# One custom VectorE operation for mask, scale and running maximum in the attention of a two-layer diffusion step

## The chip, the cores and the metric

The kernel runs on one core of a Trainium2 chip. The metric is the time on the device in microseconds; lower is better. The profile is of one execution on that core, taken by the hardware profiler; its times are microseconds from the first instruction.

## The reference: what is computed

The program is one inference step of a two-layer backbone for 128 context tokens and 512 latent tokens of width 1024. Layer 0 mixes tokens with a gated linear recurrence, layer 1 with attention; behind each comes a retrieval over 16384 small experts (PEER). The change touches only the attention of layer 1: 16 query heads, 4 key/value heads of width 64, a window of 128 latent tokens to each side, all 128 cached context keys, and a sink logit for each head that takes part in the softmax but has no value.

```
s_loc = einsum('bqkgd,bskd->bkgqs', qb, kb) * ATTN_SCALE
s_loc = where(valid, s_loc, NEG_INF)
s_ctx = einsum('bqkgd,bskd->bkgqs', qb, k_ctx) * ATTN_SCALE
p_loc, p_ctx = softmax over [s_loc, s_ctx, sink], sink column dropped
o = einsum(p_loc, vb) + einsum(p_ctx, v_ctx)
```

## The kernel before

The stages run one behind the other: recurrence, its output projection, PEER of layer 0, projections for the attention, the attention itself (`attention`, from L1674), its output projection, PEER of layer 1. Each stage is a block with a program for each engine, and the next stage's block begins when all engines have left the one before.

In the attention the work is cut into four rounds r (two head pairs p, twice each), and a round into 20 units v. A unit is one head on one tile of 128 queries: `units` runs over two query columns c, five token tiles b (tile 0 is the context, 1 to 4 the latent tokens) and two heads h. A unit looks at 1 tile of 128 keys for b = 0, 3 for b = 1 and b = 4, and 4 for b = 2 and b = 3: its scores are 128 x 128, 128 x 384 or 128 x 512. A round thus has 4 units with 1 key tile, 8 with 3 and 8 with 4, or 60 key tiles.

Each engine walks the units in a fixed order, some of them behind others (a software pipeline written out by hand):

- TensorE, iteration v: `score(v)` (L1734, L1736, L1738: q times keys into one of four PSUM banks), `turn(v-3)` (L1746: transposes of the normalised scores), `output(v-4)` (L1756: transposed scores against values, summed for both heads in PSUM).
- ScalarE, iteration v: `move(v-3)` (L1790: transposed scores from PSUM to SBUF), then `exps(v)` (L1781: exponential of the scores with the negated maximum as bias and a row sum; L1783: exponential of the sink). At a round's start it copies two query columns (L1793), which lets TensorE begin the round.
- VectorE, `step(v)` has two halves for different units. First half, unit v: scale and mask out of PSUM (L1820), maximum along the row (L1831), larger of it and the sink, negated (L1834). Second half, unit u = v-2, whose exponentials are there: row sum plus sink term (L1826), reciprocal (L1829), normalisation of the scores (L1837). The operations of the two halves are interleaved, with a drain wherever one needs the result of another. At the end of a column c, `out` copies the output from PSUM (L1846).

Semaphores count units: `sf` scores there, `mr` maximum there (ScalarE may take the exponential, TensorE may reuse the score bank), `er` exponentials there, `wr` scores normalised, `tf` transposed, `tr` moved, `of` output added, `orr` output copied. `step` raises both `mr` and `wr` at its very end:

```
if first:
    dve.sem_inc(mr, 1)
if second:
    dve.sem_inc(wr, 1)
```

The four rounds are two loops of two iterations (`eng.Fori(0, 2)` in `runs`, for p = 0 and 1), so the round number is a register on every engine, and semaphore thresholds and some addresses are worked out from it.

The same kernel has a custom VectorE operation of the kind that the change uses in PEER's gather (L791): product of two 128 x 1024 tensors of 4-byte floats with a sum along the row.

Of the kernel before, what the change touches and what calls it, by code (L numbers as in the profile page):

```python
# [8 lines left out]
P = 128  # L9
# [7 lines left out]
AH, AKV, HD = 16, 4, 64  # L17
# [7 lines left out]
SCALE = HD ** -0.5  # L25
# [9 lines left out]
ALU = mybir.AluOpType  # L35
ACT = mybir.ActivationFunctionType
AX = mybir.AxisListType.X
ds = bass.ds
# [1635 lines left out]
def attention(nc, cst, a, zT, ktp, vp, yT):  # L1674
# [11 lines left out]
    with nc.cleanup_on_exit(), ExitStack() as ctx:  # L1686
        sb = lambda n, s, d=F32: ctx.enter_context(nc.sbuf_tensor(n, s, d))
        sem = lambda n: nc.alloc_semaphore(n)
        mask = sb("at_mask", [P, 3, 4 * P])
        sink = sb("at_sink", [P, AH])  # L1690
        qs = [sb(f"at_qs{s}", [P, T]) for s in range(2)]
        ss = [sb(f"at_s{i}", [P, 4 * P]) for i in range(4)]
        pt = [sb(f"at_pt{i}", [P, 4, P]) for i in range(2)]
        nm, den, es = sb("at_nm", [P, NU]), sb("at_den", [P, NU]), sb("at_es", [P, NU])
        mx = sb("at_mx", [P, NU])
        psS = [ctx.enter_context(nc.psum_tensor(f"at_psS{i}", [P, 4 * P], F32)) for i in range(4)]
        psT = [ctx.enter_context(nc.psum_tensor(f"at_psT{i}", [P, 4, P], F32)) for i in range(2)]
        psO = ctx.enter_context(nc.psum_tensor("at_psO", [P, 2 * BANK], F32))
        c_in = sem("at_c_in")
        qr = sem("at_qr")  # L1700
        sf = sem("at_sf")
        mr = sem("at_mr")
# [5 lines left out]
        orr = sem("at_or")  # L1708
        block = ctx.enter_context(nc.Block())

        def runs(eng, one):

            for p in range(NKV):
                with eng.Fori(0, 2) as i:
                    one(p, i + 2 * p)

        @block.sync
        def _(sp):
# [4 lines left out]
        def _(pe):  # L1723
# [42 lines left out]
                    if v >= 4:  # L1766
                        output(v - 4)

            runs(pe, one)

        @block.scalar
        def _(act):
            act.sem_inc(tr, 2)
            act.wait_ge(c_in, 32)

            def one(p, r):
                def exps(v):
                    c, b, h = units[v]
                    w = P * len(keys(b))
                    act.wait_ge(mr, NU * r + v + 5)  # L1780
                    nc.scalar.activation(ss[v % 4][:, 0:w], ss[v % 4][:, 0:w], ACT.Exp, bias=nm[:, v:v + 1],  # L1781
                                         accum_out=den[:, v:v + 1])
                    nc.scalar.activation(es[:, v:v + 1], sink[:, ds(4 * r + 2 * c + h, 1)], ACT.Exp, bias=nm[:, v:v + 1])  # L1783
                    act.drain().then_inc(er, 1)

                def move(v):
                    n = len(keys(units[v][1]))
                    act.wait_ge(tf, NU * r + v + 5)
                    act.wait_ge(of, NU * r + v + 1)
                    nc.scalar.activation(pt[v % 2][:, 0:n, :], psT[v % 2][:, 0:n, :], ACT.Copy).then_inc(tr, 1)  # L1790

                for c in range(2):
                    nc.scalar.activation(qs[c][:], zT[:, ds(2 * r + c, 1), :].rearrange("p o t -> p (o t)"), ACT.Copy)  # L1793
                act.drain().then_inc(qr, 1)
                for v in range(NU + 3):
                    if v >= 3:
                        move(v - 3)
                    if v < NU:
                        exps(v)

            runs(act, one)

        @block.vector
        def _(dve):
            dve.sem_inc(mr, 4)
            dve.sem_inc(orr, 1)
            dve.wait_ge(c_in, 32)

            def one(p, r):
                def step(v):  # L1810


                    first, second = v < NU, v >= 2
                    if first:
                        c, b, h = units[v]
                        w = P * len(keys(b))
                        m = mask[:, 1, 0:w] if b == 0 else mask[:, KIND[b], 0:w]
                        dve.wait_ge(sf, NU * r + v + 1)
                        dve.wait_ge(tf, NU * r + v + 1)
                        nc.vector.scalar_tensor_tensor(ss[v % 4][:, 0:w], psS[v % 4][:, 0:w], SCALE, m,  # L1820
                                                       op0=ALU.mult, op1=ALU.add)
                    if second:
                        u = v - 2
                        wu = P * len(keys(units[u][1]))
                        dve.wait_ge(er, NU * r + u + 1)
                        nc.vector.tensor_tensor(den[:, u:u + 1], den[:, u:u + 1], es[:, u:u + 1], ALU.add)  # L1826
                    dve.drain()
                    if second:
                        nc.vector.reciprocal(den[:, u:u + 1], den[:, u:u + 1])  # L1829
                    if first:  # L1830
                        nc.vector.tensor_reduce(mx[:, v:v + 1], ss[v % 4][:, 0:w], AX, ALU.max)  # L1831
                    dve.drain()
                    if first:
                        nc.vector.tensor_scalar(nm[:, v:v + 1], mx[:, v:v + 1], sink[:, ds(4 * r + 2 * c + h, 1)],  # L1834
                                                -1.0, ALU.max, ALU.mult)
                    if second:
                        nc.vector.tensor_scalar(ss[u % 4][:, 0:wu], ss[u % 4][:, 0:wu], den[:, u:u + 1], None, ALU.mult)  # L1837
                    dve.drain()
                    if first:
                        dve.sem_inc(mr, 1)  # L1840
                    if second:
                        dve.sem_inc(wr, 1)

                def out(c):
                    dve.wait_ge(of, NU * r + 10 * c + 12)
# [7 lines left out]
                        out(0)  # L1853
                out(1)

            runs(dve, one)


class Const:
# [139 lines left out]
```

## Time and profile before

| what | value |
|---|---|
| time, median of three runs | 4606.69 us (4603.97 to 4630.42) |
| span of the profiled execution | 4616.9 us |
| attention, first mask-and-scale to last output copy | 2657.12 to 2868.68 us |
| TensorE, VectorE, ScalarE busy in round 2 (52.80 us) | 39.60, 37.86, 28.93 us |
| granted TensorE clock in rounds 1 to 4 | 0.93, 0.97, 0.94, 0.97 |

The profiled execution's span lies between the lowest and the highest of the three runs, 10.2 us above their median. The span reaches from the first to the last instruction. Busy time of TensorE is modelled at the ends of matmuls, so two matmuls that stand behind one another overlap in the table. In rows of the timeline the first number is the start, the second the duration, and square brackets hold the idle time of the engine ahead of the row and what ended it.

### The profile page before, as it was taken

The page shows a single profiled execution, that of the slowest core. Times are in us where ns is not written, and L with a number is a line of the kernel's source. Part 1 is how long each engine was busy: PE and PEld are TensorE (multiplying, and loading weights), DVE is VectorE, ACT ScalarE, POOL GpSimd, SP SyncE. Part 2 cuts the span into 40 slices and gives each one's busy share as a digit, 9 for nine tenths or more (in the row PEclk, how much of TensorE's full clock was granted, in tenths as well). Part 3 has the DMA queues.
Part 4 walks back from the last instruction along what each step waited for, and adds up shares of the span by engine and source line. Part 5 has one row for each costly group of instructions (what it writes and reads, how often), then busy time and mean ns, then how long its engine had stood idle before and what let it go on. Part 6 is the DMA issues. An engine that isn't in the chain of part 4 may idle for free. (4 is left out here: it accounts for less than half of the span.)

```text
span 4616.9 us, 55146 instructions
## 1 busy us (share of the span) xinstructions
PE 4106.9 (89%) x19374; PEld 2383.0 (52%) x19374; DVE 3093.6 (67%) x6472; ACT 1007.2 (22%) x1581; POOL 703.9 (15%) x548
## 2 busy tenths in 40 slices
PE   7999999989997779999998877998887779989998
PEld 5776775555554445544444555564454444434443
DVE  1656552577889977766663666368897978756664
ACT  2111110222335431100001154213334441000000
POOL 0000000002221112222220000001221113322220
PEclk9999999999998889999999999999998889999999
DMA  4111132229997889999992100116887889999994
GB/s 152 39 38 40 37 108 79 75 87 381 374 358 296 314 326 385 371 402 399 389 375 69 37 1 20 66 51 244 316 304 292 311 301 397 411 381 385 385 402 177
DMA packets 294118, 1104.90 MB, mean 239 GB/s; under 512 B 30960, under 2 KB 133488, under 8 KB 224880
## 3 DMA queue, kind: packets, MB, share of 16 engines
q0 software_dynamic: 74752, 539.00, 29.3%
q1 hardware_dynamic: 142512, 312.81, 19.2%
q10 hardware_dynamic: 76608, 249.86, 14.1%
q8 instruction: 149, 2.44, 0.2%
q14 instruction: 97, 0.79, 0.0%
HBM read 1007.18 MB, written 94.37 MB: 239 GB/s over the span
## 5 line engine op out<-in xcount | busy, mean ns | idle before, releaser
L779 POOL DMA_INDIRECT room_p<-in_uv,ga_eidx_p x512 | 686.2, 1340 | 3115.2 <-DVEq L806 1961.5
L1339 PE MATMUL ex_psF_p<-ex_vst_p,ex_gh_p 128*128 128x512 f32 x1848 | 816.1, 597 | 25.6 <-DVE ex_gh_p L1415 19.8
L805 DVE SCALAR_TENSOR_TENSOR ga_acc_p<-room_p,ga_ge_p,ga_acc_p 128x1024 f32<-128x1024 f32 x504 | 625.1, 1282 | 21.9 <-issue 1.7
L791 DVE CUSTOM_DVE_ANT_0 room_p<-room_p,hx_p 128x1024 f32<-128x1024 f32 x512 | 605.9, 1219 | 15.5 <-DMA room_p<-in_uv,ga_eidx_p 11.5
L1339 PEld LDWEIGHTS ex_psF_p<-ex_vst_p,ex_gh_p 128*128 128x128 f32 x1848 | 351.8, 192 | 456.3 <-issue 444.8
L1339 PE MATMUL ex_psF_p<-eh_ust_p,ex_gh_p 128*128 128x512 f32 x1224 | 535.2, 596 | 11.9 <-DVE ex_gh_p L1415 11.9
L899 PE MATMUL sl_psH_p<-h_hi_p,eh_uhi_p 128*128 128x384 bf16 x1056 | 352.8, 334 | 86.0 <-DVE eh_ulo_p L865 60.9
L865 DVE TENSOR_TENSOR eh_ulo_p<-eh_ust_p,eh_uhi_p 128x1024 bf16<-128x1024 f32 x256 | 311.1, 1224 | 126.5 <-ACT eh_uhi_p L858 108.8
L1339 PEld LDWEIGHTS ex_psF_p<-eh_ust_p,ex_gh_p 128*128 128x128 f32 x1224 | 233.6, 191 | 308.2 <-issue 308.1
L899 PE MATMUL sl_psH_p<-h_lo_p,eh_uhi_p 128*128 128x384 bf16 x1056 | 352.2, 334 | 0.0
L899 PE MATMUL sl_psH_p<-h_hi_p,eh_ulo_p 128*128 128x384 bf16 x1056 | 351.6, 333 | 0.0
L817 ACT ACTIVATE ga_ge_p<-ga_h_p 128x2 f32<-128x2 f32 x256 | 51.0, 199 | 1277.1 <-PE ex_psF_p L1339 1110.8
L353 PE MATMUL rec_psA<-rec_hT,rec_wst 128*128 128x128 f32 (+1 forms) x1024 | 308.7, 449 | 12.7 <-issue 8.6
L1215 PE MATMUL gt_ps_p<-gt_ohh_p,gt_oh_p 128*128 128x128 bf16 x768 | 183.6, 239 | 135.6 <-DVEq L1198 135.6
L663 PE MATMUL ps_psA_p<-room_p,ps_wst_p 128*128 128x128 f32 (+1 forms) x1024 | 286.5, 439 | 16.3 <-ACTq L137 16.3
L858 ACT ACTIVATE eh_uhi_p<-eh_ust_p 128x1024 bf16<-128x1024 f32 x256 | 269.7, 1055 | 129.8 <-issue 117.0
L1415 DVE TENSOR_TENSOR ex_gh_p<-ex_est_p,ex_gst_p 128x384 f32<-128x384 f32 x204 | 111.4, 559 | 218.0 <-DMA ex_est_p<-hidden 124.8
L1242 ACT ACTIVATE gt_gs_p<-gt_ps_p 128x1024 f32<-128x1024 f32 x96 | 189.3, 1971 | 258.4 <-PE gt_ps_p L1217 258.4
L798 DVE TENSOR_TENSOR ga_ge_p<-ga_ge_p,ga_gsel_p 128x2 f32<-128x2 f32 x256 | 41.2, 161 | 285.5 <-ACT ga_ge_p L817 265.3
L899 PE MATMUL gt_psH_p<-h_hi_p,eh_uhi_p 128*128 128x384 bf16 x576 | 208.0, 361 | 20.3 <-ACT eh_ge_p L887 14.2
L663 PEld LDWEIGHTS ps_psA_p<-room_p,ps_wst_p 128*128 128x128 f32 x1024 | 154.6, 194 | 128.0 <-issue 125.7
L899 PE MATMUL gt_psH_p<-h_lo_p,eh_uhi_p 128*128 128x384 bf16 x576 | 208.2, 361 | 0.0
(252 smaller groups left out, 5815.1 us busy)
## 6 DMA issues: line engine op xcount, KB each, us to landing
eh_ust_p<-in_uT SPq DMA_DIRECT2D x256, 512.0 KB, 8.2
ex_vst_p<-in_uv ACTq DMA_DIRECT2D x154, 512.0 KB, 8.3
eh_ust_p<-in_uv ACTq DMA_DIRECT2D x102, 512.0 KB, 8.5
gates<-gt_gs_p ACTq DMA_DIRECT2D x24, 2048.0 KB, 7.9
ex_gst_p<-gates SPq DMA_DIRECT2D x128, 384.0 KB, 16.2
hidden<-eh_ge_p ACTq DMA_DIRECT2D x204, 192.0 KB, 5.6
ex_est_p<-hidden SPq DMA_DIRECT2D x204, 192.0 KB, 16.2
rec_wst<-in_ada_w SPq DMA_DIRECT2D x48, 512.0 KB, 3.5
```

The source lines that it names most:

```text
L353: last = nc.tensor.matmul(out, lhs, rhs, start=(k == 0), stop=(k == KD - 1))
L663: last = nc.tensor.matmul(psA[s % 2][:, col], wst[s][:, k, :], hT[:, k, tok], start=(k == 0), stop=(k == KD - 1))
L779: self.nc.gpsimd.indirect_dma_start(self.slot[s % self.RING], None, self.uv, bass.IndirectOffsetOnAxis(self.eidx[:, s:s + 1], 0)).then_inc ...
L791: nc.vector.tensor_tensor_reduce(out=row, in0=row, in1=self.hx[:, s // W, :], scale=1.0, scalar=0.0, op0=ALU.mult, op1=ALU.add, accum_out= ...
L805: nc.vector.scalar_tensor_tensor(acc[:], row, self.gw[:, s:s + 1], acc[:], op0=ALU.mult, op1=ALU.add)
L858: self.nc.scalar.activation(self.u_hi[m % self.DEPTH][:], self.ust[m % self.RAW][:], ACT.Copy).then_inc(self.uh, 1)
L865: self.nc.vector.tensor_tensor(self.u_lo[m % self.DEPTH][:], self.ust[m % self.RAW][:], self.u_hi[m % self.DEPTH][:], ALU.subtract).then_i ...
L899: return nc.tensor.matmul(ps, a[:, m // 3, :], b[:, m // 3, :], start=(m == 0), stop=(m == 3 * KD - 1))
L1215: nc.tensor.matmul(o, oh2[n % 3][:, x // 2, :, x % 2], ohh[n % 3][:, x // 2, :, x % 2], start=True, stop=False)
L1242: nc.scalar.activation(gs[b % 2][:, :, TI * q:TI * q + TI].rearrange("p j t -> p t j"), ps[n % 3][:], ACT.Copy).then_inc(ev, 1)
L1339: last = nc.tensor.matmul(psF[:, t, x, :], gh[n % 3][:, P * t:P * t + P], vbuf[vslot[n]][:, BANK * x:BANK * x + BANK], start=(n == 0), sto ...
L1415: nc.vector.tensor_tensor(gh[n % 3][:].rearrange("p (b t) -> p b t", t=TB), src[:].rearrange("p (b t) -> p b t", t=TB), gst[n // J % 2][:, ...
```

## The change

The four operations of the first half (scale and mask, maximum, larger of it and the sink, negation) become one `tensor_tensor_reduce`, with the score from PSUM and the mask from SBUF as inputs. It writes -SCALE times (score + mask) and the minimum of that row and the negated sink, which is the negated maximum. The exponential then takes a scale of -1. A copy of the sinks with the sign flipped (`negsink`) is made once by ScalarE, and VectorE waits for it once (`flipped`). `mr` is raised behind the new operation, ahead of the second half; the second half follows with drains of its own between its three operations. The tile `at_mx` goes. The loops over head pairs are written out on TensorE, ScalarE and VectorE, so that round numbers are constants.

```diff
-        def runs(eng, one):
-            for p in range(NKV):
-                with eng.Fori(0, 2) as i:
-                    one(p, i + 2 * p)
+        def runs(one):
+            for r in range(2 * NKV):
+                one(r // 2, r)
...
             act.wait_ge(c_in, 32)
+            nc.scalar.activation(negsink[:], sink[:], ACT.Copy, scale=-1.0).then_inc(flipped, 1)
...
                     nc.scalar.activation(ss[v % 4][:, 0:w], ss[v % 4][:, 0:w], ACT.Exp, bias=nm[:, v:v + 1],
-                                         accum_out=den[:, v:v + 1])
+                                         scale=-1.0, accum_out=den[:, v:v + 1])
...
             dve.wait_ge(c_in, 32)
+            dve.wait_ge(flipped, 1)
...
                         dve.wait_ge(sf, NU * r + v + 1)
                         dve.wait_ge(tf, NU * r + v + 1)
-                        nc.vector.scalar_tensor_tensor(ss[v % 4][:, 0:w], psS[v % 4][:, 0:w], SCALE, m,
-                                                       op0=ALU.mult, op1=ALU.add)
+                        nc.vector.tensor_tensor_reduce(out=ss[v % 4][:, 0:w], in0=psS[v % 4][:, 0:w], in1=m,
+                                                       scale=-SCALE, scalar=negsink[:, at:at + 1], op0=ALU.add,
+                                                       op1=ALU.min, accum_out=nm[:, v:v + 1])
+                        dve.drain().then_inc(mr, 1)
                     if second:
                         u = v - 2
                         wu = P * len(keys(units[u][1]))
                         dve.wait_ge(er, NU * r + u + 1)
                         nc.vector.tensor_tensor(den[:, u:u + 1], den[:, u:u + 1], es[:, u:u + 1], ALU.add)
-                    dve.drain()
-                    if second:
+                        dve.drain()
                         nc.vector.reciprocal(den[:, u:u + 1], den[:, u:u + 1])
-                    if first:
-                        nc.vector.tensor_reduce(mx[:, v:v + 1], ss[v % 4][:, 0:w], AX, ALU.max)
-                    dve.drain()
-                    if first:
-                        nc.vector.tensor_scalar(nm[:, v:v + 1], mx[:, v:v + 1], sink[:, ds(4 * r + 2 * c + h, 1)],
-                                                -1.0, ALU.max, ALU.mult)
-                    if second:
+                        dve.drain()
                         nc.vector.tensor_scalar(ss[u % 4][:, 0:wu], ss[u % 4][:, 0:wu], den[:, u:u + 1], None, ALU.mult)
-                    dve.drain()
-                    if first:
-                        dve.sem_inc(mr, 1)
-                    if second:
-                        dve.sem_inc(wr, 1)
+                        dve.drain().then_inc(wr, 1)
```

## Rows read from the trace of the kernel before

**Rows 1.** The timeline of VectorE: the rounds' first mask-and-scale and the last output copy.
```profile
2657.12 0.29 DVE L1820 SCALAR_TENSOR_TENSOR at_s<-at_psS,at_mask 128x128 f32<-128x128 f32 x1 [9.72 <-PE at_psS L1734]
...
2711.14 0.29 DVE L1820 SCALAR_TENSOR_TENSOR at_s<-at_psS,at_mask 128x128 f32<-128x128 f32 x1 [1.36 <-PE at_psS L1734]
...
2816.63 0.29 DVE L1820 SCALAR_TENSOR_TENSOR at_s<-at_psS,at_mask 128x128 f32<-128x128 f32 x1 [0.69 <-PE at_psS L1734]
...
2867.86 0.82 DVE L1846 TENSOR_SCALAR yTa<-at_psO 128x640 f32 x1 [2.82 <-PE at_psO L1756]
```

**Rows 2.** The timeline of VectorE, one step with 4 key tiles, in round 2.
```profile
2720.71 0.69 DVE L1820 SCALAR_TENSOR_TENSOR at_s<-at_psS,at_mask 128x512 f32<-128x512 f32 x1 [0.38 <-issue]
2721.32 0.15 DVE L1826 TENSOR_TENSOR at_den<-at_den,at_es 128x1 f32<-128x1 f32 x1
2721.54 0.16 DVE L1829 RECIPROCAL at_den<-at_den 128x1 f32<-128x1 f32 x1
...
2723.28 0.69 DVE L1820 SCALAR_TENSOR_TENSOR at_s<-at_psS,at_mask 128x512 f32<-128x512 f32 x1 [0.38 <-issue]
```

**Rows 3.** The timeline of TensorE around the same step and ten microseconds later.
```profile
2721.13 0.39 PE L1736 MATMUL at_psS<-ktp,at_qs 128*128 128x128 f32 x2
2721.36 0.81 PE L1738 MATMUL at_psS<-ktp,at_qs 128*128 128x384 f32 x2
...
2730.78 0.66 PE L1746 MATMUL at_psT<-ident,at_s 128*128 128x128 f32 x4 [0.20 <-DVEq L1840]
2731.27 1.06 PE L1756 MATMUL at_psO<-at_pt,vp 128*128 128x128 f32 x8
2732.16 0.39 PE L1734 MATMUL at_psS<-ktp,at_qs 128*128 128x128 f32 x2
```

**Rows 4.** Groups by line and shape in the attention: busy us, mean ns of one, idle before.
```profile
L1783 ACT ACTIVATE at_es<-at_sink,at_nm 128x1 f32 x80 | 22.3, 279 | 0.0
L1820 DVE SCALAR_TENSOR_TENSOR at_s<-at_psS,at_mask 128x512 f32<-128x512 f32 x32 | 22.1, 692 | 11.6 <-issue 10.1 <-PE at_psS L1738 1.5
...
L1831 DVE TENSOR_REDUCE at_mx<-at_s 128x1 f32<-128x512 f32 x32 | 21.3, 667 | 0.0
...
L1820 DVE SCALAR_TENSOR_TENSOR at_s<-at_psS,at_mask 128x384 f32<-128x384 f32 x32 | 17.8, 558 | 12.3 <-issue 7.4 <-PE at_psS L1738 4.9
...
L1837 DVE TENSOR_SCALAR at_s<-at_s,at_den 128x512 f32<-128x512 f32 x32 | 15.3, 478 | 0.2 <-issue 0.2
```

**Rows 5.** The timeline of VectorE: custom operations of PEER, with what follows them.
```profile
1502.68 1.22 DVE L791 CUSTOM_DVE_ANT_0 room_p<-room_p,hx_p 128x1024 f32<-128x1024 f32 x1
1503.82 0.08 DVE L791 DVE_READ_ACCUMULATOR2_ANT ga_h_p<- 128x1 f32 x1
1504.03 0.16 DVE L798 TENSOR_TENSOR ga_ge_p<-ga_ge_p,ga_gsel_p 128x2 f32<-128x2 f32 x1
```

**Rows 6.** The timeline of VectorE at the end of round 2 and the start of round 3.
```profile
2758.02 0.17 DVE L1829 RECIPROCAL at_den<-at_den 128x1 f32<-128x1 f32 x1
2758.26 0.42 DVE L1837 TENSOR_SCALAR at_s<-at_s,at_den 128x384 f32<-128x384 f32 x1
2758.81 0.16 DVE L1826 TENSOR_TENSOR at_den<-at_den,at_es 128x1 f32<-128x1 f32 x1
...
2762.52 0.82 DVE L1846 TENSOR_SCALAR yTa<-at_psO 128x640 f32 x1 [2.81 <-PE at_psO L1756]
2763.88 0.29 DVE L1820 SCALAR_TENSOR_TENSOR at_s<-at_psS,at_mask 128x128 f32<-128x128 f32 x1 [0.54 <-PE at_psS L1734]
```

**Rows 7.** The timeline of ScalarE between rounds 1 and 2.
```profile
2707.82 1.28 ACT L1793 ACT_TABLE_LOAD   x1
```

**Rows 8.** The timeline of TensorE at the first transpose of round 3.
```profile
2768.51 0.47 PE L1746 MATMUL at_psT<-ident,at_s 128*128 128x128 f32 x1 [3.71 <-DVEq L1840]
```

**Rows 9.** Windows at that start: length, busy (x instructions) by engine, TensorE's granted clock, DMA.
```profile
2764.00:2768.00 4.00, 0.80 (x5) 0.40 (x3) 2.79 (x11) 1.36 (x6) 0.00 (x0) 0.92 0.00 0
2768.00:2774.00 6.00, 5.49 (x16) 3.24 (x17) 4.57 (x15) 3.21 (x11) 0.00 (x0) 0.50 0.00 0
2774.00:2776.00 2.00, 1.51 (x8) 0.90 (x8) 1.49 (x6) 0.92 (x3) 0.00 (x0) 0.95 0.03 8
```

More of the change, by code:

```diff
@@ L1689, in attention @@
         mask = sb("at_mask", [P, 3, 4 * P])
-        sink = sb("at_sink", [P, AH])
+        sink, negsink = sb("at_sink", [P, AH]), sb("at_negsink", [P, AH])
         qs = [sb(f"at_qs{s}", [P, T]) for s in range(2)]
@@ L1698, in attention @@
         psO = ctx.enter_context(nc.psum_tensor("at_psO", [P, 2 * BANK], F32))
-        c_in = sem("at_c_in")
+        c_in, flipped = sem("at_c_in"), sem("at_flipped")
         qr = sem("at_qr")
@@ L1767, in one @@
                         output(v - 4)
-            runs(pe, one)
+            runs(one)
         @block.scalar
@@ L1781, in exps @@
                     nc.scalar.activation(ss[v % 4][:, 0:w], ss[v % 4][:, 0:w], ACT.Exp, bias=nm[:, v:v + 1],
-                                         accum_out=den[:, v:v + 1])
-                    nc.scalar.activation(es[:, v:v + 1], sink[:, ds(4 * r + 2 * c + h, 1)], ACT.Exp, bias=nm[:, v:v + 1])
+                                         scale=-1.0, accum_out=den[:, v:v + 1])
+                    nc.scalar.activation(es[:, v:v + 1], sink[:, 4 * r + 2 * c + h:4 * r + 2 * c + h + 1], ACT.Exp,
+                                         bias=nm[:, v:v + 1])
                     act.drain().then_inc(er, 1)
@@ L1799, in one @@
                         exps(v)
-            runs(act, one)
+            runs(one)
         @block.vector
@@ L1817, in step @@
                         m = mask[:, 1, 0:w] if b == 0 else mask[:, KIND[b], 0:w]
+                        at = 4 * r + 2 * c + h
                         dve.wait_ge(sf, NU * r + v + 1)
                         dve.wait_ge(tf, NU * r + v + 1)
-                        nc.vector.scalar_tensor_tensor(ss[v % 4][:, 0:w], psS[v % 4][:, 0:w], SCALE, m,
-                                                       op0=ALU.mult, op1=ALU.add)
+                        nc.vector.tensor_tensor_reduce(out=ss[v % 4][:, 0:w], in0=psS[v % 4][:, 0:w], in1=m,
+                                                       scale=-SCALE, scalar=negsink[:, at:at + 1], op0=ALU.add,
+                                                       op1=ALU.min, accum_out=nm[:, v:v + 1])
+                        dve.drain().then_inc(mr, 1)
                     if second:
@@ L1854, in one @@
                 out(1)
-            runs(dve, one)
+            runs(one)
 class Const:
```

1 line of the change is left out of this document (removed).

## The prediction, made before the changed kernel was run

> **What bounds the kernel now.** I read the page's chain of work first: it runs through PEER of layer 1 and says nothing of the attention, which lies in the middle. Since the stages follow one another, a microsecond that the attention loses or gains is one of the program. So I read the stage alone: the timeline of VectorE gives its length, 210.7 us from the first mask-and-scale to the start of the last output copy [rows 1]. Rounds 2 and 3 take 52.74 and 52.75 us from first operation to first operation [rows 1, 6].
>
> The groups by line then show no engine full: all three wait for one another. What to look for is the engine whose rows end the others' waits. That is VectorE: the transposes wait for the end of its step [rows 3, 8], and ahead of its own next step it is idle only in its own issue [rows 2]. A step with 4 key tiles goes from 2720.71 to 2723.28, so 2.57 us. TensorE needs less for the same unit: 0.49 us for 4 transposes, 0.89 for 8 output matmuls; one of the latter takes 0.111 for 128 columns, a score has two of 128 and two of 384, so 2 x 0.111 + 2 x 0.333 = 0.89 [rows 3]. Together 2.27 us. VectorE sets the pace, with a margin of only 0.3 us over TensorE.
>
> **The first half of a step.** Out go, in each of 80 units, mask-and-scale, reduction and the small maximum-and-negate. In comes one custom operation with its accumulator read. No row shows it on these shapes, with a PSUM input, a minimum or a pointer as start value. The nearest row is PEER's: on 1024 columns 1.22 us until the accumulator read has ended (1503.82 + 0.08 - 1502.68) [rows 5]. The mask operation's two sizes give (692 - 558) / 128 = 1.05 ns for a column [rows 4], so I take 1.22 - 512 x 1.05 = 0.69 us for 512 columns, 0.55 for 384, 0.29 for 128, as the mask operation alone takes now (0.692, 0.558, 0.29) [rows 1, 4]. From below: 0.1 us less for each, if PEER's fixed part, 1.22 - 1.07 = 0.15 us, lay mostly under the next instruction. From above: a second pass over the columns, 0.54 us more for 512, or as much as the two operations it replaces. I take the middle because PEER's operation and the mask operation agree to the hundredth on a size at which both have a row.
>
> The Trainium skill, page "Vector Engine (DVE) Microarchitecture Reference", section "Points that are easy to get wrong", warns that an accumulating operation with two SBUF sources wider than bf16 runs at half rate. This case's trace disagrees where it can be tested: PEER's has two such sources and stays at about 1.2 ns for a column, overhead included [rows 5]. [...]
>
> **The second half.** Its three operations used to lie partly beside the first half's. Now they stand alone with drains between them: from the custom operation's end to the sum 0.13 us, as behind PEER's (1504.03 - 1503.90) [rows 5]; sum to reciprocal 0.22 [rows 2]; reciprocal to normalisation 0.24; normalisation 0.48 for 512 columns, 0.42 for 384 and, two such steps further down, 0.28 or so for 128; from its end to the next operation 0.13 (2758.81 - 2758.68) [rows 4, 6]. For 4 key tiles: 0.69 + 0.13 + 0.22 + 0.24 + 0.48 + 0.13 = 1.89 us, against 2.57. For 3: 1.69. What the added drains could cost more lies in 80 x 4 gaps: 0.05 us each is 16 us at most, less where VectorE waits anyway; I take the rows' gaps.
>
> The wait for `er` moves behind the raising of `mr`. Behind it in VectorE's queue stand the second half and the next custom operation; who would wait is TensorE's `turn`. It waits for exponentials of two units earlier, which ScalarE may now start about 0.8 us into a step instead of at its end, so I cost it at nothing. The price without that cover: 0.1 us in each step, 8 us. `sf` and `tf` are waited for as before.
>
> **The sum of a round.** VectorE's own work: custom operations 4 x 0.29 + 8 x 0.55 + 8 x 0.69 = 11.1; normalisations 4 x 0.28 + 8 x 0.42 + 8 x 0.48 = 8.3; gaps and small operations 20 x (0.13 + 0.22 + 0.24 + 0.13) = 14.4; two output copies with the gap behind them, 2 x 1.1 = 2.2. Together 36.0 us. To it come waits that are late next: TensorE's last transposes and outputs of a round, 2.81 us as now, and 0.3 of the 0.54 us ahead of the next round [rows 6]; and the units with 4 key tiles, where TensorE's 2.27 us now exceed 1.89, 8 x 0.38 = 3.0. That is 42.1 us.
>
> TensorE's clock comes on top. At the start of round 3 it is idle for 3.71 us and then runs at a granted clock of 0.50, the lower of its levels (1.2 GHz), for some 6 us [rows 8, 9]. Today this costs little, as VectorE is the pace. With shorter steps the first normalisation comes about 2 us earlier, so the idle stretch shrinks; if the clock falls all the same, TensorE at half speed is the pace for some units. From 0 to 3 us in a round; I take 1. So 43.1 us instead of 52.7.
>
> Four rounds from the first operation to the last copy's start: 4 x 43.1 = 172.4, less 1.36 us from that copy's start to where a next round would begin [rows 6], gives 171.0.
>
> **The edits that count little.** The loops written out take away one reload of ScalarE's function table, 1.28 us between rounds 1 and 2 [rows 7]: round 1 takes 54.02 us and round 2 52.74 [rows 1, 6], the difference. It is in the 210.7 and not in the 171.0. That code read for the first time costs nothing shows in rounds 1 and 3, first passes of a loop body: without the reload they take what round 2, a second pass, takes. The sign flip of the sinks is one short ScalarE instruction ahead of the query copies, 0.3 us [rows 4]; VectorE's wait for it has long ended when the first scores come, since those wait for the copies behind it. The scale in the exponential is an immediate in place of another; the first half's lost tile frees memory only.
>
> **Forecast.** 210.7 - 171.0 = 39.7, less 0.3: about 39.5 us. The profiled span, 4616.9 us, becomes 4577.4. It lies 10.2 us above the median of the runs; from 4606.7 the same microseconds give 4567.
>
> **The rivals.**
> 1. VectorE hardly waits for TensorE, the clock stays up, and gaps shrink now that thresholds are constants and not registers (the 0.38 us of issue ahead of a step [rows 2]). Without any wait for TensorE inside a round: 36.0 + 2.8 + 0.3 = 39.1, the stage 4 x 39.1 - 1.4 = 155; 55 us less, 4552 us. For it: short units leave TensorE time to work ahead. Against: steps alternate, each needs a score that stands behind the transposes and outputs of older units in TensorE's queue.
> 2. The custom operation is dearer than I take it: a second pass adds 4 x 0.13 + 8 x 0.40 + 8 x 0.54 = 8.0 us to a round, of which the 3.0 us of waits for TensorE are hidden: 5 x 4 = 20 us more, 4587. Were it built as two operations after all (the change then doesn't do what it says), with a reduction's 0.667 us [rows 4] again in each unit, about 3 us would be saved: 4604. Against: PEER's row is one instruction and one read [rows 5]. [...]
> 3. Slower: TensorE, now nearly always the pace, stays at the lower clock. 60 key tiles take 60 x 5 x 0.111 = 33.3 us of a round at the higher level and 66.7 at the lower; with the tail 71 us in place of 52.7, 73 us in all: 4680. It decides when more than some 20 us of a round lie at the lower level (each costs half a microsecond against the 9.6 us that a round gains). For it: the idle stretches at the starts and between units remain, and the clock does fall [rows 9]. Against: it is back at 0.95 within 6 us in the row of the next window, and TensorE will be idle less often, not more. The skill's page "TensorE: Matmul & The Clock Gate", section "Loop structure matters more than you think", says that matmuls with long waits between them run cold; here that is the start of a round.
>
> **How the numbers follow.** My forecast has a chance of 0.62, rival 1 0.19, rival 2 0.15, rival 3 0.04. A measurement of this kernel can tell about 1% from no change, 46 us. The forecast's own spread, 30 to 46 us saved, comes from the clock (0 to 3 us in a round) and the gaps; it stays within 1%, rival 2 too. Rival 1 lies beyond it over most of its way from 46 to 55. So faster by over 1%: 0.20; within 1%: 0.77; slower by over 1%: 0.03. The range runs from rival 1's end to just beyond rival 2's second pass: 4552 to 4590.
>
> **What the changed profile would show.** Custom rows of about 0.69, 0.55 and 0.29 us with a read of 0.08; steps of 4 key tiles 2.2 to 2.3 us apart, ended by TensorE's scores and no longer by issue; ScalarE's waits shorter; rounds of about 43 us; one table load. The first transpose of a round should come some 2 us sooner. I would be wrong if custom rows grew by half a microsecond, if gaps between the small operations exceeded 0.25 us, or if TensorE's granted clock stood near 0.5 over most of a round.

## The result, and the profile after

The changed kernel takes 4564.76 us (median of four runs, 4563.42 to 4576.89); the kernel before, run beside it, 4608.95 us (four runs, 4603.97 to 4630.42). The ratio is 0.9906 with a 95% interval of 0.9878 to 0.9934. The forecast was 4567 us. The profiled execution has a span of 4563.6 us, and 4565.12 us by the clock of the runs. For that span the forecast was 4577.4 us, 13.8 too long.

I measure the attention as the prediction did, from VectorE's first operation on the scores to the start of the last output copy. In the timeline of VectorE of the changed kernel these are, with the first operation of each round between them (columns as in [rows 1]):

```profile
2654.94 0.35 DVE L1822 CUSTOM_DVE_ANT_0 at_s<-at_psS,at_mask,at_negsink 128x128 f32<-128x128 f32 x1 [8.81 <-PE at_psS L1732]
...
2696.95 0.82 DVE L1839 TENSOR_SCALAR yTa<-at_psO 128x640 f32<-128x640 f32 x1 [2.71 <-PE at_psO L1754]
2698.01 0.35 DVE L1822 CUSTOM_DVE_ANT_0 at_s<-at_psS,at_mask,at_negsink 128x128 f32<-128x128 f32 x1 [0.23 <-PE at_psS L1732]
...
2707.04 0.75 DVE L1822 CUSTOM_DVE_ANT_0 at_s<-at_psS,at_mask,at_negsink 128x512 f32<-128x512 f32 x1 [0.23 <-issue]
2707.71 0.08 DVE L1822 DVE_READ_ACCUMULATOR2_ANT at_nm<- 128x1 f32 x1
2707.92 0.16 DVE L1830 TENSOR_TENSOR at_den<-at_den,at_es 128x1 f32<-128x1 f32 x1
2708.16 0.16 DVE L1832 RECIPROCAL at_den<-at_den 128x1 f32<-128x1 f32 x1
2708.40 0.49 DVE L1834 TENSOR_SCALAR at_s<-at_s,at_den 128x512 f32<-128x512 f32 x1
2709.12 0.75 DVE L1822 CUSTOM_DVE_ANT_0 at_s<-at_psS,at_mask,at_negsink 128x512 f32<-128x512 f32 x1 [0.23 <-PE at_psS L1736]
...
2711.20 0.62 DVE L1822 CUSTOM_DVE_ANT_0 at_s<-at_psS,at_mask,at_negsink 128x384 f32<-128x384 f32 x1 [0.23 <-PE at_psS L1736]
...
2713.30 0.62 DVE L1822 CUSTOM_DVE_ANT_0 at_s<-at_psS,at_mask,at_negsink 128x384 f32<-128x384 f32 x1 [0.38 <-PE at_psS L1736]
...
2741.45 0.35 DVE L1822 CUSTOM_DVE_ANT_0 at_s<-at_psS,at_mask,at_negsink 128x128 f32<-128x128 f32 x1 [0.23 <-PE at_psS L1732]
...
2784.86 0.35 DVE L1822 CUSTOM_DVE_ANT_0 at_s<-at_psS,at_mask,at_negsink 128x128 f32<-128x128 f32 x1 [0.23 <-PE at_psS L1732]
...
2826.76 0.82 DVE L1839 TENSOR_SCALAR yTa<-at_psO 128x640 f32<-128x640 f32 x1 [2.71 <-PE at_psO L1754]
```

The stage is 2826.76 - 2654.94 = 171.82 us long, against 210.74 [rows 1]: 38.9 us less, where 39.7 was forecast. The first three rounds take 43.07, 43.44 and 43.41 us. The steps are numbered by the unit of their first half, 0 to 19 in a round. Steps 4 and 5 take 2.01 us, against 2.57 [rows 2]; steps 6 and 7, with 4 key tiles in both halves, 2.08 (2707.04 to 2709.12 to 2711.20), against 2.64. The 2.2 to 2.3 us that the prediction named for such steps did not come. Step 8, with 3 key tiles in its first half and 4 in its second, takes 2.10 us (to 2713.30).

Everything outside this stretch is the same code, and it is not the same time: 4406.2 us in the trace of before, 4391.8 in that of after, which is why the span's forecast missed. In all the traces of this study it lies between 4382 and 4406 us. So a whole time can't tell a few microseconds. Stage lengths are steadier. No kernel's stage was traced twice, but d2 below differs from the changed kernel only in what one operation reads, and has 171.74 us against 171.82.

The groups by line and shape answer to [rows 4] (count, then busy us and mean ns of one, then idle time ahead):

```profile
L1822 DVE CUSTOM_DVE_ANT_0 at_s<-at_psS,at_mask,at_negsink 128x512 f32<-128x512 f32 x32 | 24.0, 751 | 8.1 <-issue 5.6 <-PE at_psS L1736 2.5
L1822 DVE CUSTOM_DVE_ANT_0 at_s<-at_psS,at_mask,at_negsink 128x384 f32<-128x384 f32 x32 | 19.8, 618 | 9.7 <-PE at_psS L1736 8.1 <-issue 1.6
```

The custom operation is one instruction with one read, at 751, 618 and 351 ns: 0.06 us above the mask-and-scale operation alone. The waits of the stage (microseconds in total, times, longest), before and then after:

```profile
ACT at_s L1781 <- DVEq L1838: 78.6, 80, 2.5
PE at_psT L1746 <- DVEq L1840: 46.7, 61, 3.8
```

```profile
PE at_psT L1744 <- DVEq L1835: 17.7, 31, 1.5
...
ACT at_s L1780 <- DVEq L1825: 12.2, 22, 1.3
DVE at_s L1822 <- PE at_psS L1732: 10.9, 8, 8.8
...
DVE at_s L1822 <- PE at_psS L1736: 10.7, 34, 0.7
DVE at_s L1822 <- issue: 9.0, 38, 0.6
```

TensorE's transposes waited 46.7 us for VectorE before and 17.7 now, ScalarE's exponentials 78.6 and now 12.2. VectorE's rows name TensorE's scores 34 times, which looks like a new bound; but 0.23 us stand ahead of every custom row, also where the score has long been there ("issue"). Taken off, 10.7 - 34 x 0.23 = 2.9 us are true waits for scores of 3 and 4 key tiles. For those of 1 tile (L1732) 0.5 us remain of 10.9, without the 8.81 us ahead of the stage and 7 x 0.23. That makes 3.4 us in the whole stage.

### The profile page after: what moved, and what is told of

It reads as the page before. It is cut to its first block and busy times, and to the rows that moved or that the text cites. A ratio compares the mean times of both kernels' runs of the same rounds, so it can differ in the third digit from the quotient of the medians.

```text
span 4563.6 us, 54721 instructions
## 1 busy us (share of the span) xinstructions
PE 4087.3 (90%) x19374; PEld 2377.0 (52%) x19374; DVE 3058.6 (67%) x6392; ACT 999.9 (22%) x1581; POOL 698.0 (15%) x548
## 3 DMA queue, kind: packets, MB, share of 16 engines
q8 instruction: 153, 2.51, 0.2%
## 5 line engine op out<-in xcount | busy, mean ns | idle before, releaser
L805 DVE SCALAR_TENSOR_TENSOR ga_acc_p<-room_p,ga_ge_p,ga_acc_p 128x1024 f32<-128x1024 f32 x504 | 625.2, 1282 | 21.8 <-issue 1.7
L791 DVE CUSTOM_DVE_ANT_0 room_p<-room_p,hx_p 128x1024 f32<-128x1024 f32 x512 | 605.9, 1219 | 16.1 <-DMA room_p<-in_uv,ga_eidx_p 11.9
```

Of the source, the lines that this page charges most:

```text
L791: nc.vector.tensor_tensor_reduce(out=row, in0=row, in1=self.hx[:, s // W, :], scale=1.0, scalar=0.0, op0=ALU.mult, op1=ALU.add, accum_out= ...
L805: nc.vector.scalar_tensor_tensor(acc[:], row, self.gw[:, s:s + 1], acc[:], op0=ALU.mult, op1=ALU.add)
```

## The experiments

What was open: whether VectorE's own step still sets the pace or TensorE does, how much of the gain is the loops and how much the fused operation, what the early raising of `mr` brings, and where the custom operation's 0.06 us come from. The table has the stage lengths of the profiled executions, the rest of their spans, and times with the ratio to the kernel before where several runs were made.

| kernel | stage us | rest us | time us, ratio to before [95%] |
|---|---|---|---|
| before | 210.74 | 4406.2 | |
| after | 171.82 | 4391.8 | 4564.76, 0.9906 [0.9878, 0.9934] |
| a1, loops written out alone | 203.04 | 4397.4 | 4591.49, 0.9958 [0.9941, 0.9974] |
| a3, `mr` at the end of the step | 165.17 | 4382.9 | 4554.96, 0.9883 [0.9848, 0.9919] |
| a4, sum ahead of the custom operation | 163.36 | 4390.2 | 4554.95, 0.9881 [0.9844, 0.9918] |
| a5, a3 with the drain kept | 174.25 | 4384.4 | 4560.27, one run |
| b1, custom operation twice | 227.48 | 4393.1 | 4622.15, one run |
| b2, one output matmul in a unit | 168.07 | 4395.0 | 4565.77, one run |
| c1, two drains in a step | 154.31 | 4388.3 | 4549.42, 0.9884 [0.9863, 0.9905] |
| c2, c1 and rounds joined | 149.77 | 4388.5 | 4549.68, 0.9882 [0.9862, 0.9902] |
| c3, rounds joined alone | 164.78 | 4382.1 | 4548.40, one run |
| d1, start value a constant | 167.82 | 4393.8 | 4563.15, one run |
| d2, score from SBUF | 171.74 | 4401.7 | 4574.94, one run |

**a1_loops_only.** The kernel before, with its loops over head pairs written out and nothing else:

```diff
-            for p in range(NKV):
-                with eng.Fori(0, 2) as i:
-                    one(p, i + 2 * p)
+            for r in range(2 * NKV):
+                one(r // 2, r)
...
```

> The kernel before with nothing but its loops over head pairs written out; mask, maximum and negation stay three operations. Stage meant is first mask-and-scale to the start of the last output copy, 210.7 us before and 171.8 after the whole change. Theory 1 (the fused operation shortens VectorE's step and with it the stage): here the table reload of 1.3 us goes and some of the 0.38 us of issue ahead of a step, so 2 to 10 us, a stage of 201 to 209. Rival (most of the gain is register work and branches that went with the loops): 25 us or more, a stage of 185 or less.

The stage is 7.7 us shorter, six times the table reload. Step 6 of round 2 in the timeline of VectorE shows the rest, with the end of the same step before (it starts at 2723.28 [rows 2]):

```profile
2725.91 0.69 DVE L1820 SCALAR_TENSOR_TENSOR at_s<-at_psS,at_mask 128x512 f32<-128x512 f32 x1 [0.38 <-issue]
```

```profile
2725.98 0.69 DVE L1819 SCALAR_TENSOR_TENSOR at_s<-at_psS,at_mask 128x512 f32<-128x512 f32 x1 [0.28 <-issue]
...
2728.52 0.69 DVE L1819 SCALAR_TENSOR_TENSOR at_s<-at_psS,at_mask 128x512 f32<-128x512 f32 x1 [0.28 <-issue]
```

With constant thresholds 0.28 us of issue stand ahead of the step and it takes 2.54 us, with registers 0.38 and 2.63; 80 steps x 0.1 = 8 us at most. So of the change's 38.9 us the loops are 7.7, and the fused operation with its regrouped step, put on top of them, the other 31.2. The fused operation inside register loops wasn't run. The ratio of the whole times, 0.4%, would be 12 to 27 us, more than the stage shows; the difference lies in the stages around, for which there is one trace of before only, and stays open.

**b1_custom_twice.** The doubled cost of the operation in question: if VectorE is the pace, the stage grows by all of it.

```diff
                         nc.vector.tensor_tensor_reduce(..., accum_out=nm[:, v:v + 1])
+                        dve.drain()
+                        nc.vector.tensor_tensor_reduce(..., accum_out=nm[:, v:v + 1])
                         dve.drain().then_inc(mr, 1)
```

> The changed kernel with every custom operation issued twice, with a drain between (the second writes the same values). That adds per round 4 x 0.35 + 8 x 0.62 + 8 x 0.75 = 12.4 us of VectorE's time and 20 drains of about 0.07, 55 us in all. Theory 1 (VectorE sets the pace nearly everywhere): 50 to 55 us longer, stage about 224. Rival (TensorE sets it in the units with 4 key tiles, with 3 us of slack for VectorE in a round): 40 us longer or less.

The stage grows by 55.7 us, just over the expected 50 to 55. The second operation's rows and the waits that are left:

```profile
L1826 DVE CUSTOM_DVE_ANT_0 at_s<-at_psS,at_mask,at_negsink 128x512 f32<-128x512 f32 x32 | 24.0, 751 | 4.1 <-issue 0.5
```

```profile
DVE at_s L1822 <- PE at_psS L1736: 1.9, 8, 0.3
```

With the other two sizes the second operation adds 49.4 us of work and 9.7 us of gaps, 59.1 in all. So 3.4 us were hidden, as much as the true waits for TensorE's scores in the changed kernel, of which next to nothing remains (1.9 - 8 x 0.23). All the rest shows in the stage: VectorE is the pace.

**b2_short_outputs.** The other side: take work from TensorE. Each unit makes the output matmul of its first key tile only; those of the other tiles are left out.

```diff
-                    for j, kt in enumerate(ks):
+                    for j, kt in enumerate(ks[:1]):
...
```

> The changed kernel with TensorE multiplying only the first key tile of each unit into the output: 40 of a round's 60 key tiles, 8.9 us of TensorE's work at the higher clock, are left out of that product. Theory 1 (VectorE's step sets the pace, TensorE counts only at a round's tail and in the few waits for scores): the tail of a round gets shorter by 0.9 us, the waits by about 1: 5 to 8 us in all, stage 164 to 167. Rival, as forecast (TensorE paces the units with 4 key tiles): those 3 us of waits in a round go as well, 13 us or more, stage under 159.

3.7 us, less than the 5 to 8 expected. The timeline of VectorE, last copy of round 1 and steps 7 and 8 of round 2, and a window of the same round (columns as in [rows 9]):

```profile
2699.59 0.82 DVE L1839 TENSOR_SCALAR yTa<-at_psO 128x640 f32<-128x640 f32 x1 [1.74 <-PE at_psO L1754]
...
2712.46 0.75 DVE L1822 CUSTOM_DVE_ANT_0 at_s<-at_psS,at_mask,at_negsink 128x512 f32<-128x512 f32 x1 [0.23 <-issue]
...
2714.54 0.62 DVE L1822 CUSTOM_DVE_ANT_0 at_s<-at_psS,at_mask,at_negsink 128x384 f32<-128x384 f32 x1 [0.23 <-issue]
...
2716.48 0.62 DVE L1822 CUSTOM_DVE_ANT_0 at_s<-at_psS,at_mask,at_negsink 128x384 f32<-128x384 f32 x1 [0.23 <-issue]
```

```profile
2706.00:2709.00 3.00, 3.00 (x12) 2.24 (x12) 1.99 (x6) 1.28 (x4) 0.00 (x0) 0.50 0.01 3
```

The wait ahead of the copy falls from 2.71 to 1.74 us, 4 x 0.97 = 3.9; at three of these ends the next round's first score comes 0.22 us later, which leaves 3.2. Steps with 4 key tiles in the first half stay at 2.01 and 2.08 us, but for single ones named below: that TensorE's scores end VectorE's wait in the changed kernel costs these steps nothing. Four kinds of step with fewer tiles do get shorter: steps 8 and 18 fall from 2.10 to 1.95 us, steps 10 and 11 from 1.67 and 1.94 to 1.61, together 2.3 us. These TensorE holds up in the changed kernel. In turn 2.4 us are lost: step 4 in rounds 2 and 4, and steps 1 and 15 in round 3, are 0.5 to 0.9 us longer, each while TensorE's granted clock stands at 0.50. In the changed kernel one step of the stage is hit so, step 4 of round 3, by 0.5 us.

**a3_late_max and a4_sum_beside.** What does the early raising of `mr` bring? a3 raises it at the end of the step again, as before the change, and so needs no drain behind the custom operation. a4 keeps it early, but puts the sum, with its wait for `er`, ahead of the custom operation, so that one drain serves both.

```diff
a3:
-                        dve.drain().then_inc(mr, 1)
+                        if not second:
+                            dve.drain().then_inc(mr, 1)
...
-                        dve.drain().then_inc(wr, 1)
+                        dve.drain()
+                        if first:
+                            dve.sem_inc(mr, 1)
+                        dve.sem_inc(wr, 1)
a4:
+                        nc.vector.tensor_tensor(den[:, u:u + 1], den[:, u:u + 1], es[:, u:u + 1], ALU.add)
                         nc.vector.tensor_tensor_reduce(..., accum_out=nm[:, v:v + 1])
                         dve.drain().then_inc(mr, 1)
-                        nc.vector.tensor_tensor(den[:, u:u + 1], den[:, u:u + 1], es[:, u:u + 1], ALU.add)
-                        dve.drain()
                         nc.vector.reciprocal(den[:, u:u + 1], den[:, u:u + 1])
```

> The changed kernel, but the maximum is announced at the step's end, together with the normalised scores, as in the kernel before. Theory 1 (ScalarE's exponentials have two steps of slack, so an earlier announcement is worth little): 2 to 6 us longer, from the announcement's own instruction and the first units of a round, a stage of 174 to 178. Rival (the earlier announcement is what shortens the loop between the engines): 15 us longer or more.

> The changed kernel, with the sum of the denominator issued ahead of the custom operation and without a drain between the two, so that one serial gap of each step (0.24 us) shrinks to about 0.08. Theory 1 (VectorE's own step still sets the pace, at 2.01 to 2.08 us for 4 key tiles): 80 x 0.16 = 13 us less work, of which the units where TensorE is just behind take back half; stage 164 to 167. Rival, as forecast (TensorE sets the pace of the units with 4 key tiles at 2.27 us, VectorE waits 3 us in a round): at most 80 x 0.16 - 32 x 0.16 = 8 us, and nothing in the units with 4 key tiles, whose steps stay as far apart as they are.

a3 missed: 6.7 us shorter where I expected longer. I had not counted that the edit removes a drain. The timeline of VectorE in a3:

```profile
2707.34 0.75 DVE L1822 CUSTOM_DVE_ANT_0 at_s<-at_psS,at_mask,at_negsink 128x512 f32<-128x512 f32 x1 [0.32 <-PE at_psS L1736]
2708.02 0.08 DVE L1822 DVE_READ_ACCUMULATOR2_ANT at_nm<- 128x1 f32 x1
2708.02 0.15 DVE L1831 TENSOR_TENSOR at_den<-at_den,at_es 128x1 f32<-128x1 f32 x1
```

The sum starts together with the read, 0.68 us into the step instead of 0.88. Two edits in one, so a5 was made to part them. a4 shortens the stage by 8.5 us, to just under the 164 to 167 expected; its steps 4 and 5, with 4 key tiles, fall from 2.01 to 1.84 us outside round 2, which they could not if TensorE paced them.

**a5_late_max_drained.** a3 with the drain behind the custom operation put back:

```diff
                     if first:
                         nc.vector.tensor_tensor_reduce(..., accum_out=nm[:, v:v + 1])
+                        if second:
+                            dve.drain()
```

> The changed kernel with the maximum announced at the step's end, and this time the drain behind the custom operation kept, so that the place of the announcement alone differs. Theory 1 (early announcement is worth little; the run before this one was shorter because it had lost that drain): 2 to 6 us longer than the changed kernel's 171.8, a stage of 174 to 178. Rival (a late announcement is itself the better one, it keeps TensorE from starting scores that get in the way): a stage of 165 to 168.

174.25 us: 2.4 more than the changed kernel, 9.1 more than a3. So the early `mr` is worth some 2 us (a4 against a3, both without that drain, gives 1.8, though they differ in the place of the sum as well), and the drain that it came with costs 9.1. In a5's timeline the sum starts 0.84 us into the step, and 0.32 us stand ahead of the custom operation where the changed kernel has 0.23:

```profile
2706.99 0.75 DVE L1822 CUSTOM_DVE_ANT_0 at_s<-at_psS,at_mask,at_negsink 128x512 f32<-128x512 f32 x1 [0.32 <-issue]
...
2707.83 0.16 DVE L1833 TENSOR_TENSOR at_den<-at_den,at_es 128x1 f32<-128x1 f32 x1
```

The later raising also has instructions of its own at the step's end, where the changed kernel raises each semaphore with its drain. 72 x (0.09 - 0.04) = 3.6 us would cover the 2.4, so it may be these instructions, and not that another engine is served sooner. No run parts the two.

**c1_two_drains.** The order that this points to: reciprocal of the older unit ahead of the custom operation, sum of the next behind the normalisation, so that two drains do in a step instead of four.

```diff
+                        nc.vector.reciprocal(den[:, u:u + 1], den[:, u:u + 1])
                         nc.vector.tensor_tensor_reduce(..., accum_out=nm[:, v:v + 1])
                         dve.drain().then_inc(mr, 1)
...
-                        dve.drain()
-                        nc.vector.reciprocal(den[:, u:u + 1], den[:, u:u + 1])
-                        dve.drain()
                         nc.vector.tensor_scalar(ss[u % 4][:, 0:wu], ss[u % 4][:, 0:wu], den[:, u:u + 1], None, ALU.mult)
+                    if 1 <= v <= NU:
+                        add(v - 1)
                     dve.drain().then_inc(wr, 1)
```

> The changed kernel with the second half spread out further: the reciprocal goes ahead of the custom operation, the next unit's sum behind the normalisation, so that a step has two drains in place of four. Theory 1: VectorE's step with 4 key tiles falls from 2.08 to about 1.7 us, TensorE with 1.9 to 2.1 us for such units becomes the pace there; stage 158 to 162. Rival (gaps at drains are hidden by waits for TensorE anyway, VectorE is no longer what counts): 165 or more.

154.31 us, 17.5 less than the change and more than I expected. Steps 5 and 6 of round 2 in its timeline of VectorE, and the stage's waits ahead of the reciprocal:

```profile
2704.03 0.16 DVE L1824 RECIPROCAL at_den<-at_den 128x1 f32<-128x1 f32 x1 [0.19 <-issue]
...
2705.66 0.16 DVE L1824 RECIPROCAL at_den<-at_den 128x1 f32<-128x1 f32 x1 [0.19 <-PE at_psS L1736]
...
2706.61 0.49 DVE L1837 TENSOR_SCALAR at_s<-at_s,at_den 128x512 f32<-128x512 f32 x1
2707.01 0.15 DVE L1813 TENSOR_TENSOR at_den<-at_den,at_es 128x1 f32<-128x1 f32 x1
...
2707.68 0.16 DVE L1824 RECIPROCAL at_den<-at_den 128x1 f32<-128x1 f32 x1 [0.52 <-PE at_psS L1736]
```

```profile
DVE at_den L1824 <- PE at_psS L1736: 19.3, 43, 0.8
```

In step 6, from the reciprocal's start to the sum's end are 2707.16 - 2705.66 = 1.50 us, and then VectorE waits 0.52 us for TensorE's scores. Here the pace passes to TensorE, though not everywhere: step 5 takes 1.63 us with no more than the 0.19 us that stand ahead of most steps here. Over the stage 19.3 - 43 x 0.19 = 11.1 us are true waits for scores of 3 and 4 key tiles, where the changed kernel has 2.9.

**c2_one_pipeline and c3_pipeline_alone.** Now the rounds' ends. TensorE takes the queries from `zT` in place of the copies, and the four rounds become one chain of 80 units; the second output copy of a round comes behind the next round's fourth step. c2 does so with c1's steps, c3 with the changed kernel's.

```diff
-                for c in range(2):
-                    nc.scalar.activation(qs[c][:], zT[:, ds(2 * r + c, 1), :].rearrange("p o t -> p (o t)"), ACT.Copy)
...
-                    q, out = qs[c][:, P * b:P * b + P], psS[v % 4]
+                    q, out = zT[:, 2 * r + c, P * b:P * b + P], psS[v % 4]
...
-                for v in range(NU + 4):
-                    if v < NU:
+                for v in range(4 * NU + 4):
+                    if v < 4 * NU:
                         score(v)
```

> As the run with two drains, and the four rounds joined into one pipeline of 80 units: TensorE reads the queries where they lie, so that the copies at a round's start go, and scores of the next round begin behind the last scores of the one before. What goes is three ends of rounds (2.7 us of waiting for the last outputs, about 1 us to the next first step, and the slow first units, some 5 us each) and the copies of 1.4 us. Theory 1: 4 x 36 us, TensorE nearly always busy, stage 144 to 152. Rival (the shared output bank and the copy of it hold TensorE up at each change of column as they do within a round now, 1 us eight times): 153 to 156.

> The changed kernel, steps and drains as they are, with the four rounds joined into one pipeline of 80 units as in the run before. Theory 1 (ends of rounds cost some 5 us each whatever a step costs): 3 x 5 us less and VectorE's own 39.7 us in each round, stage 155 to 160. Rival (joining the rounds was worth only the 4.5 us by which the two-drain kernels differ): 166 to 168.

c2's 149.77 us lie where expected. Windows of c2 (length; busy us of TensorE, its weight loads, VectorE, ScalarE and GpSimd; granted clock; DMA) from 2665 on show TensorE busy for 8.9 to 10.0 of 10 us, at its higher level (1.00), and VectorE for 5.1 to 7.8; two of them:

```profile
2665.00:2675.00 10.00, 9.98 (x80) 9.01 (x80) 6.74 (x31) 7.64 (x24) 0.00 (x0) 1.00 0.01 2
2675.00:2685.00 10.00, 9.15 (x62) 7.12 (x61) 7.30 (x28) 6.92 (x22) 0.00 (x0) 1.00 0.00 1
```

c3 gains 7.0 us, 2.3 for each of three joints, and lies between the two expectations, 155 to 160 and 166 to 168 us. The 2.71 us at a joint go, but VectorE's steps are as long as ever, and the first two of a round, 0.6 us long where they had no second half, now take 1.7 and 1.9. In whole times c1 and c2 are the fastest that were run several times, 1.2% under the kernel before, and can't be told from each other, nor by their ratios from a3 and a4.

**d1_start_constant and d2_score_from_sbuf.** Where are the 0.06 us? d1 starts the minimum from -80.0, so that the sink is left out of it; d2 reads the mask in place of the scores, which leaves the scores out.

```diff
d1:
-                        ... scale=-SCALE, scalar=negsink[:, at:at + 1], op0=ALU.add,
+                        ... scale=-SCALE, scalar=-80.0, op0=ALU.add,
d2:
-                        ... in0=psS[v % 4][:, 0:w], in1=m,
+                        ... in0=mask[:, 1, 0:w], in1=m,
```

> The changed kernel with a constant (-80) as the start value of the minimum in place of the pointer to the negated sink, so the sink has no part in the maximum. If the pointer is why the custom operation takes 0.751 us on 512 columns and not 0.69: 0.69 here, 0.56 for 384, stage 5 us shorter. Otherwise 0.751 as it was.

> The changed kernel with the custom operation reading a mask tile in SBUF in place of the scores in PSUM, so that no scores enter the softmax; all waits stay. If the PSUM input is why the custom operation takes 0.751 us: 0.69 here. If neither this run nor the one with the constant gets shorter, the minimum itself or the operation's fixed part on short rows is left.

Groups by line and shape of d1:

```profile
L1822 DVE CUSTOM_DVE_ANT_0 at_s<-at_psS,at_mask 128x512 f32<-128x512 f32 x32 | 22.1, 692 | 8.2 <-issue 5.6 <-PE at_psS L1736 2.6
L1822 DVE CUSTOM_DVE_ANT_0 at_s<-at_psS,at_mask 128x384 f32<-128x384 f32 x32 | 17.9, 558 | 10.3 <-PE at_psS L1736 8.7 <-issue 1.6
```

And of d2:

```profile
L1822 DVE CUSTOM_DVE_ANT_0 at_s<-at_mask,at_negsink 128x512 f32<-128x512 f32 x32 | 24.0, 751 | 8.0 <-issue 5.6 <-PE at_psS L1736 2.4
```

With a constant the operation takes 692 and 558 ns, to the nanosecond what the mask operation took [rows 4], and the stage is 4.0 us shorter. With both inputs in SBUF it stays at 751. So the 0.06 us are the start value read through a pointer, and PSUM has no part in them. The trace of before had a sign of it: PEER's custom operation (L791), which the prediction's price came from, has a constant as start value and takes 1219 ns in the mean; the operation at L805, on the same shape but with a pointer operand, takes 1282.

The Trainium skill ("Vector Engine (DVE) Microarchitecture Reference", section "Points that are easy to get wrong") says of one form of instruction, `S2S2D2_STT`, that two SBUF sources other than bf16 halve its throughput. d2's operation has two such sources, and at 751 ns is no slower than with one in PSUM; no run here shows a halving, nor whether this operation has that form.

## Why the prediction was right, and where two errors cancelled

**The total.** Forecast for a round 43.1 us, measured 43.07, 43.44 and 43.41; for the stage 171.0, measured 171.8. The share of the loops and of the early `mr` was not what the prediction thought, and two terms of its sum were wrong with opposite signs: VectorE's own work by 3.7 us too little, waits for TensorE and its clock by 3.2 us too much. That the total fits to a few tenths of a microsecond is luck. It is luck for the whole time as well, since the rest of the program moves by more than that from trace to trace.

**VectorE's own work was too small: 39.7 us in a round, not 36.0.** The custom operations take 4 x 0.351 + 8 x 0.618 + 8 x 0.751 = 12.4 us instead of 11.1, because the pointer costs 0.06 us in each (d1). The prediction was sure of 0.69 us for 512 columns because two operations agreed "on a size at which both have a row". There is no such size: PEER's row has 1024 columns, the mask operation's 512 and fewer, and what agreed was a figure scaled down. Without the pointer it is right, at 692 ns. The gaps and small operations take 20 x (0.13 + 0.24 + 0.24 + 0.23) = 16.8 instead of 14.4: the 0.22 us from sum to reciprocal became 0.24, and the 0.13 us ahead of the next custom operation, taken from a place with one wait for a semaphore between [rows 6], became 0.23 where the new step has two. That the second wait is the reason is argued and not shown. Normalisations (8.4) and copies (2.1) came as forecast. The gaps stayed inside the 0.05 us each that the prediction gave as bounds for drains, except this last one.

**TensorE's price in steps with 4 key tiles was too large.** The prediction added 0.89 + 0.49 + 0.89 = 2.27 us, all parts of one unit with 4 tiles. But iteration v holds the score of v, the transposes of v-3 and the outputs of v-4, and in the order of units only four with 4 tiles stand in a row. So never do all three have 4 tiles: in iteration 7 a score and transposes of 4 stand with outputs of 3, 0.89 + 0.49 + 0.67 = 2.05, below VectorE's 2.08. In iteration 8 a score of 3 stands with transposes and outputs of 4, again 2.05 us; there VectorE's own step is 1.95 us long (b2), and TensorE makes it 2.10. In TensorE's timeline of the changed kernel:

```profile
2708.17 0.81 PE L1736 MATMUL at_psS<-ktp,at_qs 128*128 128x384 f32 x2
2708.97 0.66 PE L1744 MATMUL at_psT<-ident,at_s 128*128 128x128 f32 x4
2709.47 0.83 PE L1754 MATMUL at_psO<-at_pt,vp 128*128 128x128 f32 x6
...
2710.36 0.60 PE L1736 MATMUL at_psS<-ktp,at_qs 128*128 128x256 f32 x2
2711.06 0.66 PE L1744 MATMUL at_psT<-ident,at_s 128*128 128x128 f32 x4
2711.55 1.06 PE L1754 MATMUL at_psO<-at_pt,vp 128*128 128x128 f32 x8
```

Four transposes stand with six output matmuls (a unit's 3 tiles, two in the trace for each), and where eight follow, the score ahead of them is a narrower one. Of the 4.0 us in a round for these waits and the clock, (171.8 + 1.1)/4 - 39.7 - 2.71 = 0.8 are left, the 1.1 being the way from the last copy to where a next round would begin. That is about the 3.4 us of true waits, over four rounds. b1 and b2 show the same from both sides.

The step that failed is "TensorE's 2.27 us now exceed 1.89": both figures were off, and in the steps that it spoke of their order was the reverse. Where TensorE does set the pace are steps with fewer tiles, and there by 0.06 to 0.33 us each (b2). The first half of rival 1, that VectorE hardly waits for TensorE, came true; its 155 us did not, as it built on 36.0. c1 reached that figure another way.

**The end of a round** was given 2.81 + 0.3 us and has 2.71; the 0.23 ahead of the next round stand ahead of every step, and so are in the gaps.

**The clock.** In round 3 the first transpose comes 2744.24 - 2741.45 = 2.79 us after the round's first operation, where it was 4.63 [rows 6, 8]: 1.8 us sooner, as forecast. In the timeline of TensorE:

```profile
2744.24 0.33 PE L1744 MATMUL at_psT<-ident,at_s 128*128 128x128 f32 x1 [1.51 <-DVEq L1835]
```

Windows of the changed kernel at the start of round 3:

```profile
2746.00:2748.00 2.00, 2.00 (x7) 1.45 (x8) 1.50 (x5) 1.27 (x4) 0.00 (x0) 0.50 0.00 0
2748.00:2750.00 2.00, 2.00 (x10) 1.64 (x9) 1.08 (x5) 0.73 (x2) 0.00 (x0) 0.65 0.00 0
2750.00:2752.00 2.00, 1.97 (x14) 1.47 (x13) 1.50 (x5) 1.56 (x5) 0.00 (x0) 1.00 0.05 12
```

At this start the lower level lasts under 4 us instead of 6 [rows 9]. Within the stage it shows only at the starts of rounds 1 and 3, where before it showed at all four; the granted clocks of the rounds are 0.97, 1.00, 0.96 and 1.00. Its price was put at 1 us in a round. Step 4 of round 3, which falls into it, takes 2.51 us in place of 2.01, with 0.72 us ahead of the next score; round 2 has none of it and is no shorter. Rival 3 had no footing (by its own 73 us in a round its time would be 4687 us, not 4680).

**What counts little.** The sign flip takes 0.21 us. One table load is left (at 2653.90 us, 1.28 long), as forecast. That the loops count 1.28 us alone was wrong by a factor of six (a1, with the old operations): the register's share of each step was inside the 0.38 us of issue that the prediction saw and gave to rival 1, while its own sum, by taking gaps from [rows 5, 6], had left it out of the new step unnoticed. That the wait for `er` moves at no cost holds: ahead of the 80 sums VectorE is idle for 9.5 us in all, 0.12 each, and no row of these names ScalarE. The early `mr` itself brings some 2 us, and the drain ahead of the sum, in the sum as a gap of 0.13, takes more away. That "code read for the first time costs nothing" was read off loop bodies. In the written-out code six steps are 0.2 to 0.4 us longer than the same step in other rounds, the same six in the changed kernel, b2 and d2, 1.7 us together; no row says why.

## What to carry to other kernels

When one engine's step sets the pace, price each explicit drain and each pointer operand in it: the fused operation with its regrouped step brought 31 us, and placing the small operations so that two drains serve a step instead of four another 17.5. Add up the other engines' work by the iteration in which it is issued, with the units that really meet there, and not by the unit. A total that comes out right is no proof of its terms; measure the terms.

## What the runs showed that I had not expected

- Without an explicit drain the sum starts with the custom operation's accumulator read, 0.68 us into the step; with one, at 0.84 to 0.88 (a3, a5, after). In 72 steps with both halves that drain cost 9.1 us, or 0.13 us each.
- A start value through a pointer costs the custom operation 59, 60 and 59 ns at 512, 384 and 128 columns (751, 618 and 351 against 692, 558 and 292 ns with a constant), a price for each instruction and not for each column.
- Ahead of a step, 0.38 us of issue with thresholds in registers, 0.28 with constants, and 0.23 in the changed kernel's order.
